# A mixture-of-experts block: the router stage rebuilt around the output projection, and the expert weights in a rotating ring of eight slots

### Which function is being tuned?

```
h  = h + mix @ w_out
hn = rms_norm(h, norm_ffn_w)
logits = hn @ router_w + router_b
top_vals, top_idx = top_k(logits, 4);  gates = softmax(top_vals)
for each expert e, for the tokens that chose it:
    gate, up = split(hn[tok] @ w_gu[e] + b_gu[e])
    gate = min(gate, 7);  up = clip(up, -7, 7)
    hid = (up + 1) * gate * sigmoid(1.702 * gate)
    h[tok] += gates[tok, e] * (hid @ w_down[e] + b_down[e])
return rms_norm(h, norm_final_w)
```

### What does the change do?

Four things are changed. **The first tile's router stage lies inside the output projection.** PE takes the projection in four runs (tile, half), and puts tile 0's transposes and router product, and part of tile 1's, between the blocks of the last run. DVE picks tile 0's experts while PE is there. **The norm is a factor.** PE turns `h` and not `hn`; the norm's weights are put in when the turned blocks are copied (`nf`, a new load of 1024 single values at the program's start), and the factor of each token is multiplied into its logits and into the one-hot matrices. **Biases by the first scatter.** `Y` starts with `b_down` and `ST` with the gates, so that the first turn's scatter adds the biases, in place of four products and four additions; a turn of PE now waits for ACT's copy into `Y` only ahead of its scatter. **Slots go round.** Piece i of the whole stream goes to place `HOMES[i % 8]`, so that pieces are loaded in the order in which PE uses them. Four experts make one round of the hardware loop, and the first four experts' loads stand ahead of it.

The core of the diff:

```diff
-AHEAD = 2
+ROUND = 4
+HOMES = (6, 7, 3, 0, 1, 2, 4, 5)
...
+            act.dma_start(nf[:, :], ffn_rows[0:1, 0, :].rearrange("a (k p) -> p (a k)", p=P),
+                          allow_slow_non_contiguous=True).then_inc(nf_loaded, 16)
...
+            def fill_piece(i, r):
+                s, e, k = home(i), (ROUND * r + i // NPIECE) % NE, i % NPIECE
+                if i >= len(HOMES):
+                    sp.wait_ge(piece_used[s], LAPS * r + turn_of(i))
...
+            for i, s in enumerate(HOMES):
+                for s_ in released[s]:
+                    sp.wait_ge(s_, 1 if s in (4, 5) else KT // 2)
+                fill_piece(i, 0)
+            n = ROUND * NPIECE
+            for i in range(len(HOMES), n):
+                fill_piece(i, 0)
             sp.wait_ge(*O_dve.past("loops"))
...
+            with sp.Fori(0, n_rounds - 1) as r:
+                for i in range(n, 2 * n):
+                    fill_piece(i, r)
...
+            out_run(0, 0)
+            out_run(0, 1)
+            out_run(1, 0)
+            out_run(1, 1, 0, 1)
+            turned(0)
+            turned(1)
+            out_run(1, 1, 1, 3)
+            turned(2)
+            out_run(1, 1, 3, 5)
+            routed(0, 0, KT)
+            out_run(1, 1, 5, 7)
+            routed(1, 0, 4)
+            out_run(1, 1, 7, 8)
+            pe.wait_ge(*O_dve.past("sel0"))
+            mm(PS[:, 0, 0:NE], tri_strict, sel_[:, 0, :], start=True, stop=True).then_inc(*O_pe.ends("pos0"))
+            mm(PS[:, 1, 0:NE], ones, sel_[:, 0, :], start=True, stop=False)
+            turned(3)
+            routed(1, 4, KT)
...
-            pe.wait_ge(*O_dve.past("b3"))
-            pe.wait_ge(*E_dve0.past("Y0"))
...
-                pe.wait_ge(E_act.sem, E_act.before + it * len(E_act.names))
+                pe.wait_ge(E_act.sem, E_act.before + it * len(E_act.names) - 1)
...
-                gather(E_pe, E_dve.past("S1", it), it)
+                pe.wait_ge(*E_dve.past("S1", it))
+                gather().then_inc(*E_pe.ends("gather", it))
+                pe.wait_ge(E_act.sem, E_act.before + it * len(E_act.names))
...
+            def evacuate(b):
+                n, k0 = b // 2, 4 * (b % 2)
+                dve.wait_ge(*O_pe.past(f"tr{b}"))
+                v.tensor_tensor(xnT[:, k0:k0 + 4, n * P:(n + 1) * P], bank3(b, 4), last(nf[:, k0:k0 + 4], P), ALU.mult)\
+                    .then_inc(*S.ends(f"ev{b}"))
...
+            v.memset(Y, 0.0).then_inc(*S.ends("Y0"))
+            add_projection(0, 0)
+            weigh(0, 0)
+            add_projection(0, 1)
+            weigh(0, 1)
+            mean(0)
+            add_projection(1, 0)
+            weigh(1, 0)
...
+            evacuate(0)
+            evacuate(1)
+            evacuate(2)
+            choose(0)
+            add_projection(1, 1)
+            place(0)
+            select(E_dve0, 0, 0, (0,))
+            evacuate(3)
+            mean(1)
+            weigh(1, 1)
+            choose(1)
+            place(1)
+            select(E_dve0, 0, 0, (1,))
```

More of the change, by code:

```diff
@@ L903, in _, with out_run @@
[L903 to L906, removed]
+            def out_run(n, f, a=0, b=KT):
+                for k in range(a, b):
+                    if n == 0 and f == 0:
+                        pe.wait_ge(*M_dve.past("mix", k))
+                        pe.wait_ge(out_loaded[k // 2], 16)
+                    ins = mm(PS[:, 4 + 2 * n + f, :], mixT[:, k, n * P:(n + 1) * P],
+                             ring2[:, S_OUT[k // 2], k % 2, f * 512:(f + 1) * 512], start=(k == 0), stop=(k == KT - 1))
+                    if n == 1 and f == 1 and k % 2:
+                        ins.then_inc(out_used[k // 2], 1)
+                if b == KT and not (n == 1 and f == 1):
+                    ins.then_inc(*O_pe.ends(f"out{n}{f}"))
@@ L908, in _, with gather @@
+            mm(PS[:, 1, 0:NE], ones, sel_[:, 0, :], start=True, stop=False)
+            turned(3)
+            routed(1, 4, KT)
             GATE, UP, XG, DN, SC = 0, 1, 2, 3, 4
             BIAS = -1
-            def gather(steps, sel_done, r):
-                pe.wait_ge(*sel_done)
-                for n in range(NT):
+            def gather(tiles=range(NT)):
+                for n in tiles:
                     for half in range(2):
@@ L917, in gather @@
                                  hn[:, n, half * 512:(half + 1) * 512], start=(n == 0), stop=(n == NT - 1))
[L918 removed]
+                return ins
             def tiles_turned(bank_, src, steps, name, r):
@@ L1673, in select, with add_projection @@
-            def select(steps, e, r):
-                for n in range(NT):
-                    v.tensor_scalar(Ssel[:, n, :], con_("slots", 0, CAP), posm[:, n, bass.ds(e, 1)], None,
-                                    ALU.is_equal).then_inc(*steps.ends(f"S{n}", r))
+            def add_projection(n, f):
+                if n == 1 and f == 1:
+                    dve.wait_ge(out_used[3], 1)
+                else:
+                    dve.wait_ge(*O_pe.past(f"out{n}{f}"))
+                hh = h[:, n, f * 512:(f + 1) * 512]
+                v.scalar_tensor_tensor(hh, bank(4 + 2 * n + f), 0.5, hh, ALU.mult, ALU.add).then_inc(*S.ends(f"h{n}{f}"))
@@ new lines, in weigh, with mean @@
+            def weigh(n, f):
+                step(f"h{n}{f}")
+                dve.wait_ge(row_ffn_loaded, 16)
+                cols = slice(f * 512, (f + 1) * 512)
+                v.tensor_tensor(hn[:, n, cols], h[:, n, cols], row_ffn[:, cols], ALU.mult).then_inc(*S.ends(f"hw{n}{f}"))
+            def mean(n):
+                dve.wait_ge(*O_act.past(f"ss{n}1"))
+                v.scalar_tensor_tensor(ss[:, 3, n:n + 1], ss[:, 2, 2 * n:2 * n + 1], EPS, ss[:, 2, 2 * n + 1:2 * n + 2],
+                                       ALU.add, ALU.add).then_inc(*S.ends(f"ms{n}"))
@@ new lines, in place, with select @@
+            def place(n):
+                step(f"sel{n}")
+                dve.wait_ge(*O_pe.past(f"pos{n}"))
+                v.scalar_tensor_tensor(posm[:, n, :], PS[:, n, 0:NE], 1.0, sel_[:, n, :], ALU.add, ALU.mult)\
+                    .then_inc(*S.ends(f"posm{n}"))
+                step(f"posm{n}")
+            def select(steps, e, r, tiles=range(NT)):
+                for n in tiles:
+                    v.tensor_scalar(Ssel[:, n, :], con_("slots", 0, CAP), posm[:, n, bass.ds(e, 1)], ss[:, 1, n:n + 1],
+                                    ALU.is_equal, ALU.mult).then_inc(*steps.ends(f"S{n}", r))
```

340 lines of the change are left out of this document (138 added, 202 removed).

### Where does the old version spend its time?

The page is one execution under the profiler, slowest core; times in us unless marked ns, Lnnn a source line. Parts: engine busy times, 40 slices in busy tenths (PEclk is TensorE's granted clock), DMA queues, the critical chain, the costliest instruction groups (busy, mean ns, idle before and its releaser), DMA issues.

```text
span 1476.8 us, 17375 instructions
## 1 busy us (share of the span) xinstructions
PE 1393.5 (94%) x6798; PEld 733.9 (50%) x6798; DVE 430.7 (29%) x1051; ACT 218.5 (15%) x477; POOL 36.2 (2%) x35
## 2 busy tenths in 40 slices
PE   7999999999999979999999999999999999999997
PEld 6888888888888533333333323333333333333332
DVE  4678544441100223113212211221131113111313
ACT  1443222221000001101101110110011001100111
POOL 0001011010000000000000000000000000000000
PEclk9999899999999979999999999999999999999999
DMA  7461523232746629999999999999999999999993
GB/s 268 156 228 35 204 75 126 99 118 72 289 167 270 237 100 424 429 427 429 430 428 429 428 428 429 428 429 428 428 429 429 428 429 429 428 429 429 428 429 131
DMA packets 58047, 474.63 MB, mean 321 GB/s; under 512 B 17968, under 2 KB 22464, under 8 KB 28192
## 3 DMA queue, kind: packets, MB, share of 16 engines
q1 hardware_dynamic: 57008, 472.37, 77.3%
q10 hardware_dynamic: 1008, 1.84, 0.4%
HBM read 471.55 MB, written 2.64 MB: 321 GB/s over the span
## 4 chain that ended last, share of the span: by engine, by line
PE 57%; DMA 38%; DVE 3%; ACT 1%; issue 1%; SPq 0%; POOLq 0%; POOL 0%; DVEq 0%
DMA ring<-moe_gu 38%; PE PS L979 16%; PE PS L588 13%; PE PS L1001 5%; PE PS L698 4%; PE PS L733 3%; PE PS L688 2%; PE PS L885 2%; PE PS L711 1%; PE PS L953 1%; PE PS L916 1%; PE PS L922 1%; PE PS L646 1%; PE PS L785 1%; PE PS L771 1%
## 5 line engine op out<-in xcount | busy, mean ns | idle before, releaser
L979 PE MATMUL PS<-ring,cqk 128*64 128x512 f32 x1536 | 346.0, 598 | 40.8 <-DMA ring<-moe_gu 25.1
L979 PEld LDWEIGHTS PS<-ring,cqk 128*64 128x64 f32 x1536 | 105.1, 137 | 277.3 <-issue 219.8
L1001 PE MATMUL PS<-ring,cv 128*64 128x512 f32 x1024 | 226.8, 595 | 0.0
L1789 DVE TENSOR_SCALAR og<-PS 128x512 f32<-128x512 f32 x32 | 22.1, 692 | 699.1 <-PE PS L979 699.1
L588 PE MATMUL PS<-xnT,ring 128*128 128x256 f32 x896 | 209.7, 386 | 0.0
L588 PEld LDWEIGHTS PS<-xnT,ring 128*128 128x128 f32 x896 | 168.7, 193 | 22.3
L1001 PEld LDWEIGHTS PS<-ring,cv 128*64 128x64 f32 x1024 | 70.7, 137 | 135.0 <-issue 127.9
L979 PE MATMUL PS<-heads,cqk 128*64 128x512 f32 x512 | 116.9, 599 | 11.1 <-ACT og L1246 11.1
L1236 ACT ACTIVATE thv<-og 128x512 f32<-128x512 f32 x32 | 20.2, 630 | 548.9 <-DVE og L1789 548.9
L1777 DVE TENSOR_TENSOR h<-h,PS 128x512 f32<-128x512 f32 x132 | 81.8, 681 | 8.1 <-PE PS L953 8.1
L979 PEld LDWEIGHTS PS<-heads,cqk 128*64 128x64 f32 x512 | 33.9, 136 | 93.0 <-issue 67.8
(11 more groups left out here) (245 smaller groups left out, 1106.7 us busy)
## 6 DMA issues: line engine op xcount, KB each, us to landing
ring<-moe_gu SPq DMA_DIRECT2D x96, 2048.0 KB, 23.9
ring<-moe_down SPq DMA_DIRECT2D x64, 2048.0 KB, 21.7
heads<-moe_gu SPq DMA_DIRECT2D x32, 2048.0 KB, 22.5
ring<-w_gdn SPq DMA_DIRECT2D x20, 1024.0 KB, 6.7
ring<-w_rg SPq DMA_DIRECT2D x8, 1024.0 KB, 9.5
ring<-w_gates SPq DMA_DIRECT2D x8, 1024.0 KB, 5.1
ring<-w_bg SPq DMA_DIRECT2D x8, 1024.0 KB, 5.1
ring<-w_gdn SPq DMA_DIRECT2D x8, 512.0 KB, 4.6
```

What stands on the lines that cost most here:

```text
L979: ins = mm(PS[half * CAP:(half + 1) * CAP, bank_, :], lhsT, rhs, start=(k == 0), stop=(k == KT - 1))
L1001: ins = mm(PS[half * CAP:(half + 1) * CAP, DN, :], hidT[:, f % 4, f // 4, :], piece(s)[:, (f % 4) * D + half * 512:(f % 4) * D + (half + 1 ...
L1789: v.tensor_scalar(eg_, bank(0), LIMIT, None, ALU.min).then_inc(*S.ends("g", it))
```

### What were the times without the change?

| | us |
|---|---|
| median of 3 runs (lowest, highest) | 1484.69 (1481.01, 1484.91) |
| the profiled execution's own time | 1478.63 |
| its span, first to last instruction | 1476.8 |
| PE busy | 1393.5 (94%) |
| DVE busy | 430.7 (29%) |
| ACT busy | 218.5 (15%) |
| mean granted clock of TensorE | 0.986 |

### What happened to the run time?

Faster: a run takes 1.7% less time than it did.

The changed kernel takes **1456.38 us** (median of four runs, 1454.43 to 1459.45), the kernel before 1482.85 (four runs, 1479.12 to 1484.91): ratio 0.9827, 95% interval 0.9804 to 0.9850. The profiled execution took 1457.37, its span is 1455.6 us; before they were 1478.63 and 1476.8. Span against span the gain is 21.2 us, forecast 20.8. The medians of the timed runs are 26.5 us apart in the first series and 22.6 in the second.

A forecast was written before the change was run, and what follows sets the result against it. The stream of expert weights, from first refill to last piece waited for, was taken as the bound. Gains 12.9 + 8.3 - 0.4 = 20.8 us took 1478.63 to 1457.8; the runs' mean distance, 4.9, gave 1462.7; range 1456 to 1470, 1473 with two rivals.

The forecast's parts named there:

- Part 1, the stage: Router stage ahead of the weight stream: first refill at 533.5 in place of 546.43, gain 12.9 us, bounds 9.5 and 15.5.
- The gather: Stage step before expert 0: only half a gather left, 3.08 / 2 us, ending at 523.0.
- the loop count: PE's entry to expert 0: load of 0.49 us and some 0.2 of register work, no longer hidden behind bias sums.
- Rival A: Router stage not shorter, tile 1's half still in series: 3 us left of the 12.9, giving 1473; chance 7%.
- rival E: Clock stays up in the stage ahead of the stream: 1460 us; chance 8%.
- Part 2, the ring: End of the stream: last wait at piece 3 of expert 31, one PE turn less behind it; gain 8.3 us.
- the term 19.6: End of the stream: the last piece waited for comes 4 pieces later, 4 x 4.90 us, subtracted from 27.9.
- Rival B: End not shorter, pieces landing unevenly or PE held at another piece: the 8.3 us lost, 1471; chance 8%.
- Rival C: Four-expert loop body not held in PE's instruction store, seven edges stall PE: slower, some 1610 at worst; chance 4%.
- Rival D: Nothing gained: stream has holes at the turns' middle, 0.65 us each, 21 in all, 1484; chance 3%.
- Part 3: Small things: shorter PE turn, 0.7 us, worth 0; one-hot factor and extra gather wait 0; nf load costs 0.4 us.
- the mean distance between the profiled execution and the three timed runs: From profile to timed runs: 4.9 us added to 1457.8 to give the forecast 1462.7.

The follow-up runs named there:

- e1: Changed kernel with the old slots, old load order and loops of two experts, keeping the new stage: median 1463.72 us, ratio 0.9876 to the kernel before.
- e2: Kernel before's router stage with the ring of eight places and four experts a round: median 1472.34 us, ratio 0.9940 to the kernel before.
- e6: Changed kernel plus five idle products in PE's gaps between the projection and expert 0: median 1454.97 us, ratio 0.9820 to the kernel before.
- e10: Changed kernel plus the five idle products in PE's gaps, run again with five rounds: 1454.10 us.
- e3: Changed kernel with eight experts a round in place of four, some 2080 PE instructions: median 1464.54 us, ratio 0.9872 to the kernel before.
- e4: Changed kernel with each turn's gate and up bias product behind block 1 in place of block 0: median 1459.49 us, ratio 0.9841 to before.
- e12: Changed kernel with both the idle products in PE's gaps and the bias product behind block 1: 1457.12 us, one run.
- e11: Changed kernel with PE's wait for ACT's copy into Y back at the start of the turn: 1459.68 us, one run.
- e5: Changed kernel without the load of nf, which is set to ones: median 1459.47 us, ratio 0.9846 to the kernel before.
- e7: Changed kernel with twelve idle products of 512 columns ahead of the first expert: 1465.78 us, one run.
- e9: Changed kernel once more, unchanged, in a second series beside the kernel before: 1457.10 us against 1479.72, ratio 0.9847.

### Why the prediction held, and where it missed

- **Part 1, the stage.** PE at expert 0: 526.42, forecast 526.3. First refill: 533.12, forecast 533.5. That the sum fits so well is in part luck, since three steps missed and cancelled. The gather ended at 523.8 in place of 523.0: it began 0.3 later, and its second half took 1.98 us at half clock in place of 1.54. The start cost nothing for the loop count: PE's queue loaded it at 524.5, while PE turned the gathered tokens (L931) and ahead of ACT's second copy, so what ended PE's wait was that copy (525.68 to 526.28) and not the 0.49 us load that I had put on the path. And from PE's start to the first release it took 6.7 us in place of 7.2, as the clock came back in 528 to 532. The other steps lie within 0.4 us of their forecast. e1 and e2 show that the part stands alone. Rival A (1473) is out; rival E, the clock that stays up, did not happen, and e6 and e10 show what it would give: some 3 us of the stage.

```profile
L948 PEldq TENSOR_LOAD <-loops x1: 488/488/488, 524.5 to 524.5; - x1
```

- **Part 2, the ring.** Forecast 8.3, measured 7.9 (930.4 to 922.5), the whole difference in the term 19.6: behind the refill, the last wait's end moved by 20.0 us (874.8 to 894.8). Piece 3 of expert 31 is the last one waited for, and the waits begin in the eleventh turn. Rival B is out.
- **Rival C** is out at 1040 instructions (branches of 0.2 us) and real at 2080 (e3).
- **Rival D**: no holes in the changed kernel, by a margin of 0.6 us, which e4 and e12 use up. The comparison I had named against it (19 us against 19.6) was the right one.
- **Part 3.** The shorter turn (0.95 us rather than 0.7) is worth 0 (e11), `nf` nothing measurable (e5) for a forecast of 0.4. One comparison beside that 0.4 is miscounted: packets of 114 B in 12 ns on each of 16 engines are 152 GB/s, a third of the stream's rate and not a tenth of it.
- **From the profile to the runs.** This step failed. I took the mean distance between the profiled execution and the three timed runs, +4.9 us, for a property of both kernels. The profiled execution of before is one draw among runs that scatter by 5 us, and the lowest of all on record: the timed runs of every series lie above it, from 1478.91 on. The changed kernel's profiled execution (1457.37) lies 0.7 above the mean of its four runs. Why the kernel before scatters upwards from its profile was not found. Without that term the forecast would have been 1457.8, with it it is 6.3 above the median.

### What carries over to other kernels?

Behind a full stream of weights the end is set by when its first refill is issued and by how much work is left behind the last piece waited for; work these two out from the stamps and price everything else at nothing until its cover runs out, counting PE's turns against the pieces of the stream and not turn against turn. A ring of slots in order of use is worth the pieces that used to come after the one waited for. Where a stage of short dependent steps follows dense products, products that nobody reads, placed in the gaps, can hold the clock; here they brought the refill 2.7 to 3.3 us forward, and the timed medians 1.4 and 3.0.

### What did the runs show that I had not expected?

The program's first products behind its first transposes, 32 passes on `W_ba` at 12.6 us, take 4.3 to 5.1 us in seven of the runs (before, after, e1, e2, e6, e7, e9) and 7.04 in the other seven, with `nf` or without. The changed kernel, and e10:

```profile
12.55 4.95 PE L576 MATMUL PS<-W_ba,xnT 128*128 128x32 f32 x32 [0.78 <-DVE xnT L1292]
17.31 9.31 PE L584 MATMUL PS<-xnT,ring 128*128 128x256 f32 x32
```

```profile
12.67 7.04 PE L576 MATMUL PS<-W_ba,xnT 128*128 128x32 f32 x32 [0.78 <-DVE xnT L1297]
19.52 9.57 PE L584 MATMUL PS<-xnT,ring 128*128 128x256 f32 x32
```

The granted clock tells the two kinds apart as well, but the fall goes with the shorter kind. In all seven runs of the first kind it falls to 0.50 in 16 to 20 us; in all seven of the second it stays at 1.00. Again the changed kernel, and e10:

```profile
16.00:18.00 2.00, 2.00 (x10) 1.91 (x10) 0.17 (x2) 0.20 (x1) 0.00 (x0) 0.50 1.05 385
```

```profile
16.00:18.00 2.00, 2.00 (x11) 2.00 (x11) 0.00 (x0) 0.00 (x0) 0.00 (x0) 1.00 1.05 385
```

So the longer 7.04 us are not a fall of the clock that the records show. The projection starts 1.5 to 4 us later in the second kind (485.3 to 486.4 against 482.2 to 483.8), which is as much as several of the effects measured here. The cause of the two kinds was not found. This difference is why the profiles are compared from the projection's start, and why one timed run of each kernel would have told nothing about 3 us.
